# Routed expert layer: gate and up products by Strassen's seven half-size products, with the tokens stationary

## The chip, the cores and the metric

One core of a Trainium2 chip runs the whole program. The metric is the device time of that core in microseconds (us). The kernel before took 2194.54 us, the median of 3 runs (2191.77 to 2197.46).

## The reference, cut to what matters

The program is one inference step of a two-layer trunk on 256 context tokens ("prompt") and 1024 latent tokens ("sample") of width 1024, in float32. Layer 0 mixes tokens by attention and a short convolution, layer 1 by a Fourier transform. Each layer ends with the same kind of expert layer, and the change lies there: 16 experts each choose their best tokens, 128 of the sample and 32 of the prompt, run a SwiGLU of hidden width 512 on them, and add the weighted rows back.

```
def expert_choice_ffn(x, w_router, w_gate, w_up, w_down):
    aff = softmax(x @ w_router)                  # per token, over 16 experts
    g, idx = top_k(aff.T, cap)                   # cap = 2 * n_tokens / 16
    xe = x[idx]                                  # (16, cap, 1024)
    hid = silu(xe @ w_gate) * (xe @ w_up)        # (16, cap, 512)
    ye = (hid @ w_down) * g                      # (16, cap, 1024)
    out = zeros.at[idx].add(ye)
```

It is run once for the prompt and once for the sample; both share an expert's weights (2 MB each of gate, up and down).

## The kernel before, in words

`experts` (L1809) is one stage, run once per layer. Each engine has its own list of instructions, written out by hand in program order; semaphores are the only coupling, and no planner is involved. What an engine has not issued yet waits behind what it is waiting at.

Fetching: GpSimd gathers the 128 sample rows of an expert by an indirect DMA (L1912), and the prompt rows of four experts together (128 rows, L1907). TensorE turns them with the identity (`turn_prompt` L1949, `turn_sample` L1962) into two PSUM banks `tp`, four 128x128 blocks each; VectorE applies the modulation, a multiplication and an addition per half (L2051, L2057, L2064, L2067), and writes `h_t`: 8 blocks of 128 channels by 160 slots, 128 sample tokens and then 32 prompt tokens. Turn number n waits until turn n-2 has been read by VectorE (`tp_kept`).

Gate and up (`up_part`, L1970): the stationary operand is a 128x128 block of weights, the moving one is `h_t`, 160 columns; 4 blocks of hidden columns j, each 8 blocks deep for gate and 8 for up. The hidden values come out already transposed, channels on partitions. ScalarE takes the SiLU (L2035), VectorE multiplies by up (L2046). While j runs on TensorE, j-1 is on ScalarE and VectorE. The next expert's rows are turned between the j.

Down: `down_sample` (L1994) has the 128 tokens stationary and two halves of 512 weight columns moving, 8 matmuls per expert. `down_prompt` (L1982) does the prompts of four experts at the end of such a batch, with 32-column stationary tiles, one expert in each quarter of the array. VectorE weights the rows (L2073, L2080), GpSimd adds them into DRAM by accumulating indirect DMAs (L1917, L1924). The prompt rows of the last four experts are instead added by a one-hot matmul (`add_up_rows`, L2004), VectorE (L2092) and a plain store.

Every float32 matmul stands as two instructions in the profile, every transpose as one.

Weights: SyncE loads gate and up of expert e once the products of e-2 are done (two buffers each), then down (four buffers, `Buffers.DOWN`).

## Time and profile before

| | us |
|---|---|
| median of 3 runs | 2194.54 |
| profiled execution, its own time | 2183.69 |
| span of the profile | 2181.9 |
| TensorE matmul busy in it | 2027.1 |
| weight loads (overlap with matmuls) | 1430.7 |
| VectorE busy | 863.0 |
| ScalarE busy | 470.3 |

The page gives each engine's busy time, then the chain of work that ended last; the other views list groups of instructions, stretches of time, or instructions in order of time. In a timeline, TensorE's matmuls are pipelined: the listed length of a matmul includes the time in which it drains while the next runs, so the rate is read from the distance between starts. A tile form as 128*64 means 128 rows by 64 stationary columns of the array.

### The profile page before, as it was taken

The numbers are of one execution on the slowest core, as the hardware profiler recorded it, in microseconds if no ns is written. First come the engines' busy times: TensorE is split into PE (matmuls) and PEld (weight loads), VectorE is DVE, ScalarE is ACT, GpSimd is POOL, SyncE is SP. The second block draws the span as 40 slices with busy tenths as digits, with TensorE's granted clock in tenths as the row PEclk, the third lists the DMA queues.
The fourth block names the chain that finished last, engine by engine and source line by source line (L and its number), as shares of the span: only waits on it lengthen the run. The fifth ranks groups of instructions, "written<-read, shape, count | busy, mean of one in ns | idle before, by whom it ended". The sixth has DMA issues, their size and how long they took to land. (4 is left out here: it accounts for less than half of the span.)

```text
span 2181.9 us, 27610 instructions
## 1 busy us (share of the span) xinstructions
PE 2027.1 (93%) x11515; PEld 1430.7 (66%) x11515; DVE 863.0 (40%) x1810; ACT 470.3 (22%) x929; POOL 154.6 (7%) x147
## 2 busy tenths in 40 slices
PE   5999999979999999999799999995998499999998
PEld 2776777755666665443587878783444387878785
DVE  2245445455666664337222222222657522222221
ACT  1222222126665563113000000001222200000000
POOL 0000000000000000001111111111000101111110
PEclk9999999989999999998899999997898699999999
DMA  9201111048444323753767878776221797878782
GB/s 354 94 29 44 43 43 41 25 104 290 176 172 168 136 98 122 264 173 135 268 234 258 305 258 305 248 227 216 99 97 58 277 330 251 302 260 302 261 283 61
DMA packets 159085, 404.29 MB, mean 185 GB/s; under 512 B 12561, under 2 KB 30664, under 8 KB 152818
## 3 DMA queue, kind: packets, MB, share of 16 engines
q1 hardware_dynamic: 142370, 344.30, 43.9%
q0 software_dynamic: 16592, 58.24, 9.3%
q8 instruction: 91, 1.49, 0.3%
q14 instruction: 32, 0.26, 0.0%
HBM read 339.46 MB, written 63.05 MB: 184 GB/s over the span
## 5 line engine op out<-in xcount | busy, mean ns | idle before, releaser
L1970 PE MATMUL experts_gu<-experts_h_t,shared_w_gate 128*128 128x160 f32 x2048 | 303.0, 302 | 4.1 <-issue 4.1
L1970 PEld LDWEIGHTS experts_gu<-experts_h_t,shared_w_gate 128*128 128x128 f32 x2048 | 289.1, 192 | 19.1 <-issue 19.1
L1970 PE MATMUL experts_gu<-experts_h_t,shared_w_up 128*128 128x160 f32 x2048 | 299.7, 300 | 0.0
L1970 PEld LDWEIGHTS experts_gu<-experts_h_t,shared_w_up 128*128 128x128 f32 x2048 | 285.8, 191 | 0.0
L2046 DVE TENSOR_TENSOR experts_hid<-experts_act,experts_gu 128x160 f32<-128x160 f32 x128 | 41.2, 322 | 478.9 <-ACT experts_act L2035 478.9
L1994 PE MATMUL experts_dn<-shared_w_down,experts_hid 128*128 128x512 f32 x512 | 225.9, 594 | 0.0
L523 PE MATMUL proj_cv<-proj_h_t,proj_w_in 128*128 128x256 f32 x960 | 212.4, 379 | 2.6 <-DVE proj_h_t L720 2.6
L2035 ACT ACTIVATE experts_act<-experts_gu 128x160 f32<-128x160 f32 x128 | 38.8, 303 | 813.0 <-PE experts_gu L1970 813.0
L523 PEld LDWEIGHTS proj_cv<-proj_h_t,proj_w_in 128*128 128x128 f32 x960 | 181.8, 191 | 28.6 <-issue 4.7
L1994 PEld LDWEIGHTS experts_dn<-shared_w_down,experts_hid 128*128 128x128 f32 x512 | 94.9, 190 | 113.7 <-issue 113.7
L1008 PE MATMUL attn_sc<-attn_keys_s,attn_q_s 96*128 96x512 f32 (+1 forms) x384 | 154.7, 539 | 3.8 <-DVE attn_pr_t L1141 2.8
L1123 DVE TENSOR_REDUCE attn_least<-attn_sc 128x1 f32<-128x512 f32 (+1 forms) x192 | 109.7, 599 | 101.7 <-PE attn_sc L1008 101.7
L1008 PEld LDWEIGHTS attn_sc<-attn_keys_s,attn_q_s 96*128 96x128 f32 x384 | 67.7, 189 | 90.8 <-issue 64.3
L1074 ACT ACTIVATE attn_pr<-attn_sc,attn_neg 128x1280 f32<-128x1280 f32 x64 | 84.9, 1327 | 128.0 <-DVE attn_neg L1125 128.0
L1081 ACT ACTIVATE attn_pr<-attn_pr,attn_inv 128x512 f32<-128x512 f32 (+2 forms) x144 | 106.3, 785 | 3.5 <-DVE attn_inv L1131 3.5
L516 PE MATMUL proj_lp<-proj_w_in,proj_h_t 128*128 128x384 f32 (+1 forms) x320 | 93.6, 452 | 3.3 <-DVE proj_h_t L720 3.3
L516 PEld LDWEIGHTS proj_lp<-proj_w_in,proj_h_t 128*128 128x128 f32 x320 | 61.6, 193 | 33.3 <-issue 4.9
L1141 DVE COPY attn_pr_t<-attn_sc 128x512 f32<-128x512 f32 x128 | 82.6, 686 | 1.7 <-PE attn_sc L1022 1.7
L1022 PE MATMUL attn_sc<-all_ident,attn_pr 128*128 128x128 f32 x640 | 80.7, 273 | 0.1
L1022 PEld LDWEIGHTS attn_sc<-all_ident,attn_pr 128*128 128x128 f32 x640 | 74.0, 141 | 6.8 <-ACT attn_pr L1081 0.5
L1043 PE MATMUL attn_o<-attn_pr_t,attn_vals_s 128*64 128x128 f32 x1280 | 76.9, 275 | 0.6 <-DVE attn_pr_t L1141 0.6
L1043 PEld LDWEIGHTS attn_o<-attn_pr_t,attn_vals_s 128*64 128x64 f32 x1280 | 69.2, 137 | 6.0 <-issue 5.2
(412 smaller groups left out, 2111.0 us busy)
## 6 DMA issues: line engine op xcount, KB each, us to landing
shared_w_gate<-w_gate_l SPq DMA_DIRECT2D x32, 2048.0 KB, 9.5
shared_w_up<-w_up_l SPq DMA_DIRECT2D x32, 2048.0 KB, 17.3
shared_w_down<-w_down_l SPq DMA_DIRECT2D x32, 2048.0 KB, 22.3
attn_w_mod<-w_mod_l SPq DMA_DIRECT2D x40, 1024.0 KB, 6.6
proj_w_in<-w_in_l SPq DMA_DIRECT2D x3, 2048.0 KB, 19.8
proj_x<-x POOLq DMA_DIRECT2D x10, 512.0 KB, 4.2
shared_w_down<-x SPq DMA_DIRECT2D x10, 512.0 KB, 4.5
layer_room_a<-w_mod_l SPq DMA_DIRECT2D x4, 1024.0 KB, 10.2
```

The lines of the kernel that those rows point to most:

```text
L516: last = pe.matmul(lp[:, base:base + hi - lo], h_t[n // 2 % 2][:, k, cols], w_in[:, k, lo:hi], start=(k == 0), stop=(k == KD - 1))
L523: last = pe.matmul(cv[bank][:, j * PAIR:(j + 1) * PAIR], w_in[:, k, base + j * P:base + (j + 1) * P], h_t[p % 2][:, k, :], start=(k == 0), ...
L1008: pe.matmul(sc[b][:, lo:hi], q_s[tile % 2][:, h * P:(h + 1) * P], keys_s[:, h, lo:hi], start=True, stop=True).then_inc(s_full, 1)
L1022: last = pe.transpose(sc[b][:, m * P:(m + 1) * P], pr[b][:, m * P:(m + 1) * P], per.ident[:])
L1043: last = pe.matmul(o_ps[VH * side:VH * (side + 1), base:base + width], vals[:, m, h * VH:(h + 1) * VH], pr_t[n % 4][:, m * width:(m + 1) * ...
L1074: act.activation(pr[b][:], sc[b][:, 0:K], ACT.Exp, bias=neg[b][:, 0:1], scale=-1.0, accum_out=total[b][:, 0:1]).then_inc(p_ready, 1)
L1081: act.activation(pr[b][:, lo:hi], pr[b][:, lo:hi], ACT.Copy, scale=inv[b][:, a:a + 1]).then_inc(p_scaled, 1)
L1123: ch.add(dve.tensor_reduce(least[:, k:k + 1], sc[b][:, lo:hi], AX.X, ALU.min))
L1141: dve.tensor_copy(pr_t[n % 4][:, lo:hi], sc[n % 2][:, lo:hi]).then_inc(v_kept, 1)
L1970: last = pe.matmul(gu[j % 2][:, m * SLOTS:(m + 1) * SLOTS], w[u][:, k, j * P:(j + 1) * P], h_t[u][:, k, :], start=(k == 0), stop=(k == KD ...
L1994: last = pe.matmul(dn[half][:], hid[i][:, k, 0:CAP_S], wd[i][:, k, cols], start=(k == 0), stop=(k == KF - 1))
L2046: dve.tensor_tensor(hid[e % BATCH][:, j, :], act_sb[j % 2][:], gu[j % 2][:, SLOTS:2 * SLOTS], ALU.mult).then_inc(hid_ready, 1)
```

## The change

The two factors are cut in halves: the 128 tokens into tokens 0 to 63 (`LOW`) and 64 to 127 (`HIGH`), the 1024 channels into two halves of 4 blocks, and gate | up as one 1024-column matrix into gate and up. Seven products of half size with sums and differences (Winograd's form of Strassen) take the place of eight. The stationary operand is now 64 tokens, the moving one 512 weight columns; two products run at a time, one in array columns 0 to 63 and one in 64 to 127 (`pair`). The seventh product is cut in two halves of 256 columns, so that it too fills both column halves.

- VectorE forms four sums of 128x2048 weights per expert (t1 to t4, into the two down buffers that are given up: `Weights.DOWN` is 2) and four sums of 128x256 tokens (s1 to s4). `third_sum` (t3) and `fourth_sum` (t4) have the form of the two sums shown; t4 waits for the third pair of the expert before, t3 for its fourth.
- ScalarE copies partial products out of PSUM, in part from one half of the partitions to the other, and VectorE adds them.
- Hidden values now have tokens on partitions, so TensorE turns them (`turn_hidden`, `turn_hidden_prompt`), and ScalarE copies them back, before the down product.
- Prompts go expert by expert: gate and up with 32 tokens stationary in each of the four column quarters, each quarter 256 weight columns; down alike; each expert's prompt rows are added by a DMA of 128 quarter rows, indices `at_q`. `add_up_rows` and its loads are gone.
- The loads of down wait for the down products of two experts before.

The core of the diff (lines taken out stand in the listing above):

```diff
+        dve.tensor_scalar(per.at_q[:], self.banks[0][:, 4:4 + NE], 4.0, self.quarter[:], ALU.mult, ALU.add)
+        dve.tensor_copy(per.g_q[:], self.banks[0][:, 4 + NE:4 + 2 * NE])
...
+        first_add, second_add = row(1)[:, 0:FF], row(1)[:, FF:2 * FF]
+        ys = [row(2 + u) for u in range(2)]
+        yp = [row(4)[:, u * QUARTER:(u + 1) * QUARTER] for u in range(2)]
...
+        s_t = s.sb("s_t", [P, 4, HALF_K, HALF_S])
+        g_sb, u_sb, hid = s.sb("g_sb", [P, FF]), s.sb("u_sb", [P, FF]), s.sb("hid", [P, FF])
+        hid_t, act_p, hid_pt = s.sb("hid_t", [P, KF, CAP_S]), s.sb("act_p", [P, QUARTER]), s.sb("hid_pt", [P, KF * CAP_P])
+        s1, s2, s3, s4 = (s_t[:, m, :, :] for m in range(4))
+        t1, t2 = (weights.down[2][:, 2 * m:2 * m + 2, :].rearrange("p a (b f) -> p (a b) f", b=2) for m in range(2))
+        t3, t4 = (weights.down[3][:, 2 * m:2 * m + 2, :].rearrange("p a (b f) -> p (a b) f", b=2) for m in range(2))
...
+                for e in range(2, NE):
+                    sp.wait_ge(gp_full, e - 1)
+                    weights.load_gate_up(sp, e)
+                    sp.wait_ge(dp_full, e - 1)
                     weights.load_down(sp, e)
...
+                    pool.wait_ge(yp_ready, e + 1)
                     wait(pool, yp_out, 16 * e)
...
+                    pool.indirect_dma_start(prompt_out, bass.IndirectOffsetOnAxis(per.at_q[:, e:e + 1], 0), yp[e % 2], None,
...
+                def pair(low, high):
+                    for k in range(HALF_K):
+                        for out, stationary, moving, fresh in (low, high):
+                            last = pe.matmul(out, stationary[:, k, :], moving[:, k, :], start=(fresh and k == 0), stop=(k == HALF_K - 1),
+                                             skip_group_check=True)
+                            if out is low[0]:
+                                low_last = last
+                    return low_last, last
...
+                def prompts(e, lo, hi):
                     u = e % 2
...
+                    for k in range(lo, hi):
+                        for q in range(4):
+                            w, cols = (wg, wu)[q // 2][u], slice(q % 2 * QUARTER, (q % 2 + 1) * QUARTER)
+                            last = pe.matmul(gp[q * CAP_P:(q + 1) * CAP_P, 0:QUARTER], h_t[u][:, k, CAP_S:SLOTS], w[:, k, cols],
+                                             start=(k == 0), stop=(k == KD - 1), skip_group_check=True)
+                    return last
...
+                def products(e):
+                    u = e % 2
+                    head, tail = slice(0, HALF_K), slice(HALF_K, KD)
+                    a11, a12 = h_t[u][:, head, LOW], h_t[u][:, tail, LOW]
+                    a22 = h_t[u][:, tail, HIGH]
+                    b11, b21, b22 = wg[u][:, head, :], wg[u][:, tail, :], wu[u][:, tail, :]
+                    pe.wait_ge(wgu_in[u], 32 * (e // 2 + 1))
+                    pe.wait_ge(hs_ready, 2 * (e + 1))
+                    pe.wait_ge(sums_ready, 4 * (e + 1))
+                    pe.wait_ge(t1_ready, e + 1)
+                    wait(pe, hid_t_ready, 2 * e)
+                    low, high = pair((yq[LOW, :], s1, t1, True), (zp[HIGH, :], a11, b11, True))
+                    low.then_inc(y_full, 1)
+                    high.then_inc(z_full, 1)
+                    pe.wait_ge(hp_ready, e + 1)
+                    wait(pe, hid_p_ready, e)
+                    prompts(e, 0, HALF_K)
+                    pe.wait_ge(t2_ready, e + 1)
+                    pe.wait_ge(z_kept, 4 * e + 1)
+                    pe.wait_ge(y_moved, e + 1)
+                    low, high = pair((yq[LOW, :], s4, b22, False), (zp[HIGH, :], s2, t2, False))
+                    low.then_inc(y_full, 1)
+                    high.then_inc(z_full, 1)
+                    pe.wait_ge(t4_ready, e + 1)
+                    wait(pe, yp_ready, e)
+                    low, high = pair((zp[LOW, 0:FF // 2], a22, t4[:, :, FF // 2:FF], True), (xq[HIGH, 0:FF // 2], a22, t4[:, :, 0:FF // 2], True))
+                    high.then_inc(x4_full, 1)
+                    pe.wait_ge(t3_ready, e + 1)
+                    pe.wait_ge(z_kept, 4 * e + 2)
+                    low, high = pair((xq[LOW, :], a12, b21, True), (zp[HIGH, :], s3, t3, False))
+                    low.then_inc(x2_full, 1)
+                    high.then_inc(z_full, 1)
+                    prompts(e, HALF_K, KD).then_inc(gp_full, 1)
+                def turn_hidden(e):
+                    pe.wait_ge(hid_ready, e + 1)
+                    for j in range(KF):
+                        last = pe.transpose((zp, yq)[j // 2][:, j % 2 * P:(j % 2 + 1) * P], hid[:, j * P:(j + 1) * P], per.ident[:])
+                        if j % 2:
+                            last.then_inc(hid_full, 1)
+                def turn_hidden_prompt(e):
+                    pe.wait_ge(hid_p_ready, e + 1)
+                    for j in range(2):
+                        last = pe.transpose(xq[:, j * HALF_S:(j + 1) * HALF_S], hid_p[HIGH, j * P:(j + 1) * P], per.ident[HIGH, HIGH])
+                    last.then_inc(hid_p_full, 1)
+                def down_sample(e, half):
+                    cols = slice(half * BANK, (half + 1) * BANK)
+                    wait(pe, ys_ready, 2 * (e - 1) + half + 1)
+                    for k in range(KF):
+                        if half == 0 and k % 2 == 0:
+                            pe.wait_ge(hid_t_ready, 2 * e + k // 2 + 1)
+                        last = pe.matmul(dn[half][:], hid_t[:, k, :], wd[e % 2][:, k, cols], start=(k == 0), stop=(k == KF - 1))
+                    last.then_inc(dn_full, 1)
+                def down_prompt(e):
+                    pe.wait_ge(hid_pt_ready, e + 1)
+                    for k in range(KF):
+                        at = HALF_S * (k % 2) + CAP_P * (k // 2)
+                        for q in range(4):
+                            last = pe.matmul(dp[q * CAP_P:(q + 1) * CAP_P, :], hid_pt[:, at:at + CAP_P], wd[e % 2][:, k, q * QUARTER:(q + 1) * QUARTER],
+                                             start=(k == 0), stop=(k == KF - 1), skip_group_check=True)
+                    last.then_inc(dp_full, 1)
                 for half in range(2):
...
+                    products(e)
+                    if ends_batch(e) and e + 1 < NE:
+                        for half in range(2):
+                            turn_prompt(e // BATCH + 1, half)
+                    if e + 1 < NE:
+                        turn_sample(e + 1, 0)
+                        if not ends_batch(e):
+                            turn_sample(e + 1, 1)
+                    turn_hidden(e)
+                    if ends_batch(e) and e + 1 < NE:
+                        turn_sample(e + 1, 1)
+                    pe.wait_ge(wd_in[e % 2], 16 * (e // 2 + 1))
+                    down_sample(e, 0)
+                    turn_hidden_prompt(e)
+                    down_sample(e, 1)
+                    down_prompt(e)
...
+                    act.wait_ge(z_full, 3 * e + 1)
+                    wait(act, gate_ready, e)
+                    act.activation(first_add[LOW, :], zp[HIGH, :], ACT.Copy).then_inc(z_kept, 1)
+                    act.wait_ge(y_full, 2 * e + 1)
+                    wait(act, up_ready, e)
+                    act.activation(yq[HIGH, :], yq[LOW, :], ACT.Copy).then_inc(y_moved, 1)
+                    act.wait_ge(z_full, 3 * e + 2)
+                    act.activation(second_add[LOW, :], zp[HIGH, :], ACT.Copy).then_inc(z_kept, 1)
+                    act.wait_ge(x4_full, e + 1)
+                    act.activation(xq[HIGH, FF // 2:FF], zp[LOW, 0:FF // 2], ACT.Copy).then_inc(x4_moved, 1)
+                    act.wait_ge(z_full, 3 * e + 3)
+                    act.activation(first_add[HIGH, :], zp[HIGH, :], ACT.Copy).then_inc(z_kept, 1)
+                    act.activation(second_add[HIGH, :], zp[HIGH, :], ACT.Copy).then_inc(z_kept, 1)
+                    act.wait_ge(gate_ready, e + 1)
+                    act.activation(g_sb[:], g_sb[:], ACT.Silu).then_inc(silu_ready, 1)
+                    act.wait_ge(gp_full, e + 1)
+                    wait(act, hid_p_ready, e)
+                    act.activation(act_p[HIGH, :], gp[LOW, 0:QUARTER], ACT.Silu).then_inc(act_p_ready, 1)
+                    wait(act, dn_full, 2 * e)
+                    for half in range(2):
+                        act.wait_ge(hid_full, 2 * e + half + 1)
+                        act.activation(hid_t[:, 2 * half:2 * half + 2, :].rearrange("p k c -> p (k c)"), (zp, yq)[half][:, 0:2 * P],
+                                       ACT.Copy).then_inc(hid_t_ready, 1)
+                    act.wait_ge(hid_p_full, e + 1)
+                    wait(act, dp_full, e)
+                    act.activation(hid_pt[:], xq[:, 0:KF * CAP_P], ACT.Copy).then_inc(hid_pt_ready, 1)
...
+                def first_sum(e):
+                    if e >= NE:
+                        return
+                    _, b12, _ = weight_blocks(e)
+                    dve.wait_ge(wgu_in[e % 2], 32 * (e // 2 + 1))
+                    wait(dve, y_full, 2 * e - 1)
+                    dve.tensor_tensor(t1, b12, wg[e % 2][:, 0:HALF_K, :], ALU.subtract).then_inc(t1_ready, 1)
+                def second_sum(e):
+                    if e >= NE:
+                        return
+                    _, _, b22 = weight_blocks(e)
+                    dve.wait_ge(t1_ready, e + 1)
+                    wait(dve, z_full, 3 * e - 1)
+                    dve.tensor_tensor(t2, b22, t1, ALU.subtract).then_inc(t2_ready, 1)
...
+                    a11, a12, a21, a22 = (h_t[u][:, rows, cols] for cols in (LOW, HIGH) for rows in (head, tail))
+                    dve.wait_ge(hs_ready, 2 * (e + 1))
+                    wait(dve, z_full, 3 * e)
+                    dve.tensor_tensor(s1, a21, a22, ALU.add).then_inc(sums_ready, 1)
+                    dve.tensor_tensor(s3, a11, a21, ALU.subtract).then_inc(sums_ready, 1)
+                    dve.wait_ge(sums_ready, 4 * e + 1)
+                    dve.tensor_tensor(s2, s1, a11, ALU.subtract).then_inc(sums_ready, 1)
...
+                def hidden(e):
+                    dve.wait_ge(x2_full, e + 1)
+                    dve.wait_ge(x4_moved, e + 1)
+                    dve.wait_ge(z_kept, 4 * e + 3)
+                    dve.tensor_tensor(g_sb[:], xq[:], first_add, ALU.add).then_inc(gate_ready, 1)
+                    dve.wait_ge(z_kept, 4 * e + 4)
+                    dve.wait_ge(y_full, 2 * e + 2)
+                    dve.wait_ge(y_moved, e + 1)
+                    dve.tensor_tensor(u_sb[:], yq[:], second_add, ALU.add).then_inc(up_ready, 1)
+                    dve.wait_ge(silu_ready, e + 1)
+                    dve.wait_ge(up_ready, e + 1)
+                    wait(dve, hid_full, 2 * e)
+                    dve.tensor_tensor(hid[:], g_sb[:], u_sb[:], ALU.mult).then_inc(hid_ready, 1)
+                def hidden_prompt(e):
+                    dve.wait_ge(act_p_ready, e + 1)
+                    wait(dve, hid_p_full, e)
+                    dve.tensor_tensor(hid_p[HIGH, :], act_p[HIGH, :], gp[HIGH, 0:QUARTER], ALU.mult).then_inc(hid_p_ready, 1)
+                def rows_prompt(e):
+                    dve.wait_ge(dp_full, e + 1)
+                    wait(dve, yp_out, 16 * (e - 1))
+                    dve.scalar_tensor_tensor(out=yp[e % 2], in0=dp, scalar=per.g_q[:, e:e + 1], in1=gate_p,
                                              op0=ALU.mult, op1=ALU.mult).then_inc(yp_ready, 1)
...
+                    first_sum(e + 1)
+                    hidden(e)
+                    second_sum(e + 1)
+                    hidden_prompt(e)
+                    if ends_batch(e) and e + 1 < NE:
+                        for half in range(2):
+                            modulate_prompt(e // BATCH + 1, half)
+                    place_prompt(e + 1)
                     for half in range(2):
...
+                        modulate_sample(e + 1, half)
+                    rows_sample(e, 0)
+                    token_sums(e + 1)
+                    fourth_sum(e + 1)
+                    rows_sample(e, 1)
+                    third_sum(e + 1)
+                    rows_prompt(e)
```

## Rows read from the trace of the kernel before

**Rows 1.** The page, busy time, share of the span and instructions of each engine.

```profile
PE 2027.1 (93%) x11515; PEld 1430.7 (66%) x11515; DVE 863.0 (40%) x1810; ACT 470.3 (22%) x929; POOL 154.6 (7%) x147
```

**Rows 2.** Stretches: length; busy us of PE, PEld, DVE, ACT, POOL; clock, DMA share, GB/s.

```profile
1062.60:1498.05 435.45, 435.45 (x2705) 353.53 (x2706) 97.71 (x186) 19.41 (x64) 54.60 (x42) 0.99 0.77 266
1732.30:2168.44 436.14, 434.11 (x2704) 352.24 (x2705) 99.60 (x189) 19.40 (x64) 55.76 (x43) 0.99 0.76 263
```

**Rows 3.** Timeline, TensorE, one ordinary expert: start us, length us, instruction, count.

```profile
1131.30 2.34 PE L1970 MATMUL experts_gu<-experts_h_t,shared_w_up 128*128 128x160 f32 x16
1133.47 0.60 PE L1962 MATMUL experts_tp<-all_ident,rest_room_b 128*128 128x128 f32 x4
1133.91 7.03 PE L1994 MATMUL experts_dn<-shared_w_down,experts_hid 128*128 128x512 f32 x16
1140.78 2.34 PE L1970 MATMUL experts_gu<-experts_h_t,shared_w_gate 128*128 128x160 f32 x16
```

**Rows 4.** The same timeline, TensorE, around the prompts' down products.

```profile
1159.48 0.60 PE L1962 MATMUL experts_tp<-all_ident,rest_room_b 128*128 128x128 f32 x4
1160.01 7.07 PE L1982 MATMUL experts_dp<-shared_w_down,experts_hid 128*32 128x512 f32 x64
1167.02 7.13 PE L1994 MATMUL experts_dn<-shared_w_down,experts_hid 128*128 128x512 f32 x16
1173.99 1.25 PE L1970 MATMUL experts_gu<-experts_h_t,shared_w_gate 128*128 128x160 f32 x8
```

**Rows 5.** Timeline of the attention, TensorE, 64-column stationary tiles.

```profile
502.16 1.08 PE L1043 MATMUL attn_o<-attn_pr_t,attn_vals_p 128*64 128x256 f32 x8
503.18 2.42 PE L1008 MATMUL attn_sc<-attn_keys_s,attn_q_s 96*128 96x512 f32 x6
```

**Rows 6.** Groups of instructions by line and shape: count, busy us, mean ns, idle before.

```profile
L2067 DVE TENSOR_TENSOR experts_h_t<-experts_h_t,all_shift_l 128x512 f32<-128x512 f32 x64 | 44.3, 692 | 2.2
L1682 DVE TENSOR_TENSOR shared_w_down<-shared_w_down 128x1024 f32<-128x1024 f32 x5 | 6.1, 1225 | 0.2
L2057 DVE TENSOR_TENSOR experts_h_t<-experts_hp_t,all_shift_l 128x256 f32<-128x256 f32 x32 | 13.4, 418 | 0.1
L2080 DVE SCALAR_TENSOR_TENSOR experts_ys<-experts_dn,all_g_s,experts_gate 128x512 f32<-128x512 f32 x32 | 24.0, 751 | 77.0 <-PE experts_dn L1994 77.0
L1652 ACT ACTIVATE mix_stage<-mix_acc 128x512 f32<-128x512 f32 x16 | 9.4, 595 | 19.9 <-PE mix_acc L1570 19.9
L1088 ACT ACTIVATE attn_pr_t<-attn_sc 128x256 f32<-128x256 f32 x64 | 23.9, 373 | 1.0 <-PE attn_sc L1022 1.0
```

**Rows 7.** Timeline, ScalarE and VectorE, after a gate and up product.

```profile
1133.67 0.30 ACT L2035 ACTIVATE experts_act<-experts_gu 128x160 f32<-128x160 f32 x1 [4.48 <-PE experts_gu L1970]
1134.01 0.32 DVE L2046 TENSOR_TENSOR experts_hid<-experts_act,experts_gu 128x160 f32<-128x160 f32 x1 [2.80 <-ACT experts_act L2035]
```

**Rows 8.** DMA issues of layer 0's experts: count, KB each, median us to landing.

```profile
shared_w_up<-w_up_l SPq DMA_DIRECT2D x14, 2048.0 KB, 17.4
shared_w_down<-w_down_l SPq DMA_DIRECT2D x14, 2048.0 KB, 23.1
```

**Rows 9.** Timeline, where layer 0's expert stage begins.

```profile
1056.67 1.94 PE L1949 MATMUL experts_tp<-all_ident,shared_w_down 128*128 128x128 f32 x8 [9.96 <-PEq L1471]
1057.79 0.69 DVE L2051 TENSOR_TENSOR experts_hp_t<-experts_tp,all_scale_l 128x512 f32<-128x512 f32 x1 [9.78 <-PE experts_tp L1949]
1062.60 4.61 PE L1970 MATMUL experts_gu<-experts_h_t,shared_w_gate 128*128 128x160 f32 x16 [2.03 <-issue]
```

**Rows 10.** Timeline, where layer 0's expert stage ends and the next begins.

```profile
1499.28 1.54 POOL L1917 DMA_INDIRECT x_sample<-layer_room_a,all_at_s  x1 [29.91 <-DVE layer_room_a L2080]
1510.48 0.32 SPq L2240 DMA_DIRECT2D mix_x_a<-x_sample  x1
```

**Rows 11.** Timeline, TensorE, just after the attention.

```profile
847.62 2.81 PE L1545 MATMUL mix_acc<-layer_room_a,rest_first 128*128 128x512 f32 x6 [3.34 <-PEq L932]
```

**Rows 12.** Stretch around it, columns as in Rows 2.

```profile
840.00:850.00 10.00, 6.01 (x56) 4.13 (x54) 3.53 (x10) 1.36 (x3) 0.00 (x0) 1.00 0.21 42
```

## What the change does to the time, told before it was run

> **What bounds the kernel now.** I read the page first: TensorE is busy 2027.1 us of the 2181.9 us span, the other engines less than half of it [rows 1]. Then the two expert stages by stretches: 435.45 us, of which TensorE is busy 435.45, and 436.14 with 434.11; VectorE has 97.71 us of work there and ScalarE 19.41, at a granted clock of 0.99 [rows 2]. So TensorE sets the time, through what it streams, and it never waits in the loop. The timeline gives rates from start to start [rows 3]: 16 passes of 160 columns take 2.17 us (0.136 each), 4 turns 0.44 (0.109 each), 16 passes of 512 columns 6.87 (0.429 each, so 0.215 for 256). An ordinary expert is 8 x 2.17 + 2 x 0.44 + 6.87 = 25.1 us.
>
> Everything else has room: VectorE 77% idle, and the loads land 17.4 us (gate and up) and 23.1 us (down) after issue [rows 8], against 25 us per expert. The change is thus a trade: TensorE streams less, and hands partial results to two engines that had nothing urgent to do.
>
> **What TensorE streams.** Two things in it depend on narrow tiles running side by side. They do: 64 passes with 32 stationary columns take 7.01 us (four abreast would be 16 x 0.429 = 6.86), and 8 passes of 256 columns with 64 stationary columns take 1.02 us (two abreast 4 x 0.215 = 0.86) [rows 4, 5]. New work per expert, each matmul being two passes:
> - three pairs over all 512 columns, 4 blocks x 2 passes x 0.429 = 3.43 each, and the third pair at 256 columns 1.72: 12.01 us;
> - prompts' gate and up, 8 blocks x 2 passes x 0.215 = 3.44;
> - turns of the next rows 0.87, of the hidden values 0.44, of the prompts' hidden values about 0.2;
> - down 6.87; prompts' down, 4 x 2 x 0.215 = 1.72 (before, 7.01 per four experts: the same).
>
> Sum 25.55 us, against 25.1 + 7.01/4 + 0.87/4 + the switch below = 27.15 per expert on average. That is what the seven products save: 1.9 us less streaming for gate and up, 0.64 us of new turns.
>
> **Switches between tile shapes.** Going to the 32-column tiles and back shows as three small losses [rows 4]: 0.09 us before them (1159.48 + 0.44 to 1160.01), 7.01 - 6.86 = 0.15 in them, 6.97 - 6.87 = 0.10 after; 0.34 for two switches, 0.17 each. The attention's 64-column block loses 1.02 - 0.86 = 0.16 inside alone [rows 5]. The new order has eight switches per expert: into pair 1 (from the prompts' down), to prompts, to pair 2, after pair 4 to prompts, to full-width turns, to the 64-row turns of the prompts' hidden values and back, and to the prompts' down. No row shows 32 columns next to 64 columns (four of the eight) nor the 64-row form. Bounds: 0 and 0.17 each; I take 0.17, since both kinds of narrow tile that the trace has show it. 8 x 0.17 = 1.36 us per expert, before 0.34 per four.
>
> The Trainium skill, TensorEngine Tiling (Array Packing), Key Properties, says that a change of tiling mode drains TensorE, while going from tile to tile does not. The trace's 0.34 us there and back agrees; by the page all eight are to be paid, which is the value taken.
>
> **The chain after pair 4.** Count from its last slot (P). By the rows, ScalarE starts 0.20 us after TensorE's slot ends (1133.47 to 1133.67) and VectorE 0.04 after ScalarE ends [rows 3, 7]. ScalarE copies 512 columns (0.60) to P+0.8; VectorE adds (0.69) to P+1.5; ScalarE's SiLU (0.60, the copy's rate) to P+2.15, the second addition beside it; VectorE multiplies (0.69) to P+2.95; TensorE may turn the hidden values at about P+3.05 [rows 6, 7]. Its cover is the second half of the prompts, 1.72, two switches 0.34, and the next turns 0.87: P+2.95. So 0.1 us is open. Then the first two turns 0.22, hand-over 0.2, ScalarE's copy of 256 columns 0.37, hand-over 0.1 [rows 6]: down starts 0.9 us after the turns began, and 0.44 of that was turning: 0.45 open. Cycle of an ordinary expert: 25.55 + 1.36 + 0.1 + 0.45 = 27.5 us.
>
> The other hand-overs inside the products are covered. Pair 2 waits for two copies of ScalarE (0.2 + 0.6 + 0.6 = 1.4) behind prompts and two switches (2.06); pair 4 for one (0.8) behind pair 3 (1.72).
>
> **Batch ends.** After experts 3, 7 and 11 the new order is: both prompt turns, then `turn_sample(e+1, 0)`, then `turn_hidden(e)`. The third turn needs the PSUM bank of the first, which VectorE empties in `modulate_prompt`, and that is queued behind `hidden` (P+2.95), `second_sum` and `hidden_prompt`. The sum is 128x2048; from 0.692 for 512 and 1.225 for 1024 columns [rows 6] it is 1.225 + 2 x 0.533 = 2.29 us. So: P+5.25, `hidden_prompt` 0.42 to P+5.65, `modulate_prompt` 0.69 to P+6.35, TensorE goes on at P+6.45 instead of P+2.95, and down starts at P+7.75 instead of P+3.95: 3.8 us more, three times a layer.
>
> **VectorE as a whole.** Sums 4 x 2.29 = 9.2, token sums about 1.5, hidden 2.1, modulation 2.75, prompts' placing and product 0.85, rows 2 x 0.75 + 0.45: 18.3 us of 27.5 [rows 6]. Its order holds: `token_sums` is done at P+11, the next pair 1 may start at P+13.3; t4 at P+13.3 (needed about P+22), t3 at P+16.2 (P+24). `first_sum(e+2)` stands before `hidden(e+1)` and needs new weights: issue at about P+1.9, landing 17.4 later [rows 8], sum done at P+21.6; `hidden(e+1)` has its inputs at P+28.3. 6.7 us of slack.
>
> **Edges.** Start of a stage: the first two sums, 4.6 us, stand before the first modulation. VectorE started at 1057.79 and could start at about 1056.65; from there to the first product it was 4.71 + 0.1 us [rows 9]. New: 1056.65 + 4.6 + 4.55 (0.16 of waiting falls away) + 1.5 (token sums) + 0.1 = 1067.4 instead of 1062.60: +4.8. End: the sample rows are issued 1.2 us after down ends (1498.05) and the next stage opens at 1510.48, 11.2 after that issue [rows 2, 10]. Now a second accumulating DMA follows: prompts' down 1.9, VectorE 0.65, behind GpSimd's 1.54 for the sample rows, so issued at down's end + 3.1; about 10.2 to land and open: +0.9. The table changes of the choice (a few instructions of 0.1 to 0.2 us) lie beside the first gather: nothing. The loads removed at the end were beside the sample's DMA: nothing.
>
> **Sum.** Down's end of the last expert, from the first product: 12 x 27.5 + 3 x 31.3 + (27.5 - 1.9) = 449.5 us, before 435.45: +14.1. With the edges +4.8 + 0.9: +19.8 per layer, +39.6 for two. On the profiled execution's own 2183.69 us that is 2223; the median of the runs shown stands 10.9 us higher, and on that it is 2234 us, 1.8% slower.
>
> **Rivals.**
> - *Switches are free* (they overlap with the hand-overs). Cycle 25.55 + 0.45 + 0.45 = 26.45; a layer 12 x 26.45 + 3 x 30.25 + 24.7 = 432.9, with edges +3.1; 2201 us. For: each loss is tenths of a us and has waits beside it. Against: both narrow blocks of the trace lose it.
> - *Late weights.* `first_sum(e+1)` holds up `hidden(e)` once a landing takes 24 us instead of 17.4; above that every us costs a us per expert. Down takes 23.1 behind gate and up [rows 8], and prompt rows now go in pieces of 1 KB. With landings of 26 us, +2 x 30: about 2290. Against: gate and up are now issued alone, down 11 us later.
> - *The clock falls at batch ends.* TensorE idles 3.5 us there. An idle of 3.34 us left the clock at 1.00 [rows 11, 12]; at the stage's begin, after 9.96 us of waiting, 16 passes took 4.61 us instead of 2.34 [rows 3, 9]. Six such losses of 2.3: +14, 2248 us. The Trainium skill, TensorE: Matmul & The Clock Gate (Why this matters for your kernels), wants no long idle gaps between bursts of matmuls; if 3.5 us counts as long, this is what happens.
> - *Faster.* The saved streaming arrives whole: switches free, and turning and multiplying hidden values hidden too (VectorE and ScalarE pipelining their hand-overs), in the place between pair 4 and down, batch ends included. Cycle 25.55, plus 0.87 per batch end: 16 x 25.55 + 2.6 - 1.7 = 409.7, with edges -20 per layer: 2154 us. It decides below a cycle of 26.3 us with batch ends as worked out. Against: the serial chain is three instructions of fixed length plus a copy.
>
> **How the numbers follow.** Forecast 0.57, clock 0.08, late weights 0.13, switches free 0.15, faster 0.07. Within 0.3% (2188 to 2201, about what this measurement can tell from no change) lies a little more than half of the free switches: 0.10; faster 0.07; slower 0.83. The range runs from 2203 (nearly free switches) to 2272 (half of late weights), leaving out about 2 in 10.
>
> **What would show it.** In the profile after: 16 passes of 512 columns with 64 stationary in about 3.43 us per pair; about 0.17 us at each change of form; TensorE idle before the down product about 0.45 us per expert, and 3.5 us before the third turn of a batch end, released by `modulate_prompt`; an ordinary cycle of 27.5 us and a stage of about 450; VectorE around 300 us busy per stage; PEclk 0.9 or more. Wrong if narrow pairs run one after the other (cycle near 40 us), if the cycle is under 26.3, or if TensorE waits for a landing.

## The result, and the profile after

The changed kernel takes 2249.25 us (median of 4 runs, 2242.58 to 2257.99) beside 2196.0 of the kernel before (4 runs, 2191.77 to 2198.36): ratio 1.0247 [1.0208, 1.0286], slower. The forecast was 2234 with a range of 2203 to 2272: the sign and the range held, the point was 15 us low. The profiled execution took 2242.58 us, its span 2240.8, against 2183.69 and 2181.9: +58.9 of span where the steps gave +39.6. The same kernel timed again beside the later experiments (`e8_changed_again`, below) gave 2252.43 and 1.0279 [1.0251, 1.0308].

The page of the changed kernel, to be read against [rows 1]:

```profile
span 2240.8 us, 29928 instructions
PE 2033.8 (91%) x12217; PEld 1104.2 (49%) x12217; DVE 1226.1 (55%) x2078; ACT 596.6 (27%) x1153; POOL 269.0 (12%) x155
```

TensorE is busy about as long as before although it streams less, VectorE 363 us more. Busy time alone doesn't tell why: the stretches do. First and second row: a layer from the first product to the end of down, the counterparts of [rows 2]. Third: an ordinary expert, from its pair 1 to the next. Fourth: one with a batch end. The last two: inside that batch end, before and after TensorE's third turn (four transposes, the first that needs an emptied PSUM bank again). Columns as in [rows 2].

```profile
1064.06:1522.99 458.93, 440.60 (x3025) 190.38 (x3025) 274.88 (x313) 83.78 (x177) 108.71 (x45) 0.98 0.75 245
1768.27:2226.90 458.63, 439.59 (x3025) 190.60 (x3025) 274.98 (x313) 83.76 (x177) 108.17 (x45) 0.99 0.75 243
...
1122.12:1149.74 27.62, 27.17 (x194) 11.58 (x190) 17.55 (x21) 5.14 (x11) 7.50 (x3) 1.00 0.82 270
1149.74:1182.70 32.96, 29.44 (x202) 13.82 (x198) 19.99 (x24) 5.23 (x11) 7.80 (x4) 0.95 0.76 245
1165.00:1170.30 5.30, 1.89 (x25) 1.12 (x16) 5.14 (x7) 1.16 (x3) 0.00 (x0) 1.00 0.59 162
1170.30:1173.80 3.50, 3.39 (x13) 2.96 (x14) 2.93 (x5) 0.75 (x2) 0.00 (x0) 0.52 1.05 401
```

A layer is 23.5 us longer, the ordinary expert 27.62 (forecast 27.5), the batch end 32.96 (forecast 31.3). In the batch end the clock column falls to 0.52 once TensorE goes on, that is to its lower level: TensorE had stood still for 3.52 us.

Where a layer's 458.9 us stand, against the 409.7 of pure streaming (the forecast's figure for the rival "faster"): waits of the ordinary expert 16 x 0.84 = 13.4 (0.27 before the hidden values' turn and 0.57 before down, read below); changes of tile form 16 x 1.23 = 19.7 (what is left of 27.62 - 25.55); batch ends 3 x (5.35 - 0.87) = 13.4 (5.35 is 32.97 - 27.62, and 0.87 of it are the prompts' turns, which the 409.7 has); the first expert 2.8 more than the others. Sum 459.0. The streaming alone would have saved 25.7 us of 435.45; 49 came back. Of these, 2.8 are no news: the kernel before pays as much for its first expert.

The timeline of the ordinary expert after pair 4, whose last slot ends at P = 1136.32 (a slot is the distance from one start to the next; start us, length us, engine, line; in brackets the idle time before and its releaser; prompt products and weight loads left out):

```profile
1136.46 0.59 ACT L2070 ACTIVATE layer_room_a<-experts_zp 64x512 f32<-64x512 f32 x1 [3.10 <-PE experts_zp L1954]
...
1137.18 0.69 DVE L2178 TENSOR_TENSOR experts_g_sb<-experts_xq,layer_room_a 128x512 f32<-128x512 f32 x1 [9.01 <-ACT layer_room_a L2070]
...
1137.91 0.63 ACT L2073 ACTIVATE experts_g_sb<-experts_g_sb 128x512 f32<-128x512 f32 x1 [0.37 <-DVE experts_g_sb L2178]
...
1138.18 1.09 PE L1935 MATMUL experts_tp<-all_ident,rest_room_b 128*128 128x128 f32 x8
...
1138.57 0.69 DVE L2186 TENSOR_TENSOR experts_hid<-experts_g_sb,experts_u_sb 128x512 f32<-128x512 f32 x1
...
1139.32 0.44 PE L2006 MATMUL experts_zp<-all_ident,experts_hid 128*128 128x128 f32 x2
...
1139.85 0.38 ACT L2080 ACTIVATE experts_hid_t<-experts_zp 128x256 f32<-128x256 f32 x1 [0.91 <-PE experts_zp L2006]
...
1140.38 1.10 PE L2022 MATMUL experts_dn<-shared_w_down,experts_hid_t 128*128 128x512 f32 x2 [0.41 <-ACT experts_hid_t L2080]
```

The hidden values are turned at P+3.00 (forecast 3.05) and down starts at P+4.06 (forecast 3.95). TensorE's cover, the next rows' turns, starts at P+1.86; at 0.109 us for each of the eight it ends at P+2.73, not at the forecast P+2.95. So TensorE waits 0.27 us there (forecast 0.1). The four turns of the hidden values end at P+3.49, which leaves 0.57 us before down (forecast 0.45).

The same view at a batch end, P = 1163.93 (VectorE's order is the thing to read):

```profile
1166.19 0.69 DVE L2186 TENSOR_TENSOR experts_hid<-experts_g_sb,experts_u_sb 128x512 f32<-128x512 f32 x1
1166.80 2.28 DVE L2111 TENSOR_TENSOR shared_w_down<-shared_w_up,shared_w_down 128x2048 f32<-128x2048 f32 x1
1169.12 0.42 DVE L2191 TENSOR_TENSOR rest_room_b<-experts_act_p,experts_gp 64x256 f32<-64x256 f32 x1
1169.57 1.29 DVE L2152 TENSOR_TENSOR experts_hp_t<-experts_tp,all_scale_l 128x512 f32<-128x512 f32 x2
1170.41 1.09 PE L1935 MATMUL experts_tp<-all_ident,rest_room_b 128*128 128x128 f32 x4 [3.52 <-DVE experts_hp_t L2152]
...
1171.29 0.63 PE L2006 MATMUL experts_zp<-all_ident,experts_hid 128*128 128x128 f32 x2
...
1173.00 1.44 PE L2022 MATMUL experts_dn<-shared_w_down,experts_hid_t 128*128 128x512 f32 x2
```

The third turn comes at P+6.48 (forecast 6.45), released by `modulate_prompt`, which stood behind the 2.28 us sum. From there the four turns take 0.88 us instead of 0.44, and down starts at P+9.07 instead of the forecast P+7.75.

The timeline of the stage's begin, the counterpart of [rows 9]:

```profile
1052.99 2.29 DVE L2103 TENSOR_TENSOR shared_w_down<-shared_w_up,shared_w_gate 128x2048 f32<-128x2048 f32 x1 [8.49 <-PEq L1476]
1055.31 2.29 DVE L2111 TENSOR_TENSOR shared_w_down<-shared_w_up,shared_w_down 128x2048 f32<-128x2048 f32 x1
...
1064.06 1.08 PE L1954 MATMUL experts_yq<-shared_w_down,experts_s_t 128*64 128x512 f32 x1 [3.77 <-DVE experts_s_t L2147]
```

From the opening (the first turn on TensorE) to the first product it is 11.07 us in both layers, 5.93 before: +5.1 (forecast +4.8). The product's length of 1.08 us instead of 0.64 is again the low clock: pair 1 takes 5.53 us (1064.06 to 1069.59) instead of 3.59.

The loads, DMA issues of layer 0's experts as in [rows 8]:

```profile
shared_w_gate<-w_gate_l SPq DMA_DIRECT2D x14, 2048.0 KB, 9.0
shared_w_up<-w_up_l SPq DMA_DIRECT2D x14, 2048.0 KB, 14.1
shared_w_down<-w_down_l SPq DMA_DIRECT2D x14, 2048.0 KB, 11.0
x_sample<-layer_room_a,all_at_s POOLq DMA_INDIRECT x15, 11.1
x_prompt<-rest_room_b,all_at_q POOLq DMA_INDIRECT x14, 8.1
```

They land sooner than before (up 17.4, down 23.1 there). "Late weights" did not happen.

The part before the expert stages, which the change leaves nearly as it was, is not the same from profile to profile: the first expert stage opens at 1056.7 us in the kernel before and between 1053.0 and 1069.3 in the nine profiles after it. In the two profiles compared here it came out even by chance: 3.7 us less ahead of layer 0's experts, 3.7 us more between its next stage's opening and layer 1's experts.

### The profile page after: what moved, and what is told of

It is laid out like the page before. It is cut to its first block and busy times, and to the rows that moved or that the text cites. A ratio compares the mean times of both kernels' runs of the same rounds, so it can differ in the third digit from the quotient of the medians.

```text
span 2240.8 us, 29928 instructions
## 1 busy us (share of the span) xinstructions
PE 2033.8 (91%) x12217; PEld 1104.2 (49%) x12217; DVE 1226.1 (55%) x2078; ACT 596.6 (27%) x1153; POOL 269.0 (12%) x155
## 5 line engine op out<-in xcount | busy, mean ns | idle before, releaser
L2022 PE MATMUL experts_dn<-shared_w_down,experts_hid_t 128*128 128x512 f32 x512 | 238.2, 608 | 10.4 <-ACT experts_hid_t L2080 10.4
L1954 PE MATMUL experts_zp<-shared_w_down,experts_s_t 128*64 128x512 f32 x512 | 231.8, 595 | 0.0
L2022 PEld LDWEIGHTS experts_dn<-shared_w_down,experts_hid_t 128*128 128x128 f32 x512 | 93.8, 194 | 111.4 <-issue 109.2
L1954 PE MATMUL experts_yq<-shared_w_down,experts_s_t 128*64 128x512 f32 x256 | 120.0, 613 | 7.5 <-DVE experts_s_t L2147 7.5
L1965 PE MATMUL experts_gp<-shared_w_up,experts_h_t 128*32 128x256 f32 x1024 | 122.9, 382 | 0.0
L1965 PE MATMUL experts_gp<-shared_w_gate,experts_h_t 128*32 128x256 f32 x1024 | 122.9, 382 | 0.0
L1954 PE MATMUL experts_zp<-shared_w_gate,experts_h_t 128*64 128x512 f32 x256 | 120.1, 613 | 0.0
L1954 PE MATMUL experts_yq<-shared_w_up,experts_s_t 128*64 128x512 f32 x256 | 116.7, 598 | 0.0
L1954 PE MATMUL experts_xq<-shared_w_gate,experts_h_t 128*64 128x512 f32 x256 | 115.1, 592 | 0.0
L2103 DVE TENSOR_TENSOR shared_w_down<-shared_w_up,shared_w_gate 128x2048 f32<-128x2048 f32 x32 | 73.4, 2293 | 57.9 <-PE experts_yq L1954 25.5
## 6 DMA issues: line engine op xcount, KB each, us to landing
proj_w_in<-w_in_l SPq DMA_DIRECT2D x3, 2048.0 KB, 19.3
```

Source lines behind the costliest of these rows:

```text
L1954: last = pe.matmul(out, stationary[:, k, :], moving[:, k, :], start=(fresh and k == 0), stop=(k == HALF_K - 1), skip_group_check=True)
L1965: last = pe.matmul(gp[q * CAP_P:(q + 1) * CAP_P, 0:QUARTER], h_t[u][:, k, CAP_S:SLOTS], w[:, k, cols], start=(k == 0), stop=(k == KD - 1), ...
L2022: last = pe.matmul(dn[half][:], hid_t[:, k, :], wd[e % 2][:, k, cols], start=(k == 0), stop=(k == KF - 1))
L2103: dve.tensor_tensor(t1, b12, wg[e % 2][:, 0:HALF_K, :], ALU.subtract).then_inc(t1_ready, 1)
```

## The experiments

My theory: the time is form changes, the chain behind pair 4, and at batch ends VectorE's order plus the clock. The rivals: the form changes are free and something else fills the 2 us per expert; the VectorE sums slow everything (by load or by memory traffic) rather than by their place; the loads of weights. The first four ran beside one set of runs of the kernel before (2188.89 us, 7 runs), the other four beside another (2190.68, 23 runs). Ratios are to the kernel before. "Cycle" is from pair 1 of an expert to pair 1 of the next.

### e1: VectorE's order at batch ends

```diff
-                    second_sum(e + 1)
-                    hidden_prompt(e)
                     if ends_batch(e) and e + 1 < NE:
                         for half in range(2):
                             modulate_prompt(e // BATCH + 1, half)
+                    second_sum(e + 1)
+                    hidden_prompt(e)
```

> VectorE's list alone is changed: at a batch end modulate_prompt stands ahead of second_sum and hidden_prompt. Theory (the third turn waits for VectorE behind second_sum, and TensorE's idle time there lets the clock fall): the third turn starts 3.7 to 3.8 us after the last pair's end instead of 6.5, TensorE's idle time there falls from 3.5 to about 0.9 us, the six falls of the clock go, a batch-end expert takes about 28.5 to 29 us instead of 32.8, the whole 6 x 4 = 24 us less than the changed kernel: ratio to before about 1.013. Rival (the wait is for the bank but the clock falls anyway): 6 x 2.7 = 16 us less, and PEclk still dips three times a layer. Rival (the wait is for the gathered rows): no change, ratio 1.025.

Measured: 2227.79 us, 1.017 [1.0141, 1.0200]. The batch end as a stretch, and TensorE's timeline in it:

```profile
1165.68:1194.40 28.72, 27.98 (x203) 12.46 (x199) 18.65 (x23) 5.14 (x11) 7.51 (x3) 1.00 0.84 277
```

```profile
1181.74 1.09 PE L1935 MATMUL experts_tp<-all_ident,rest_room_b 128*128 128x128 f32 x8
1183.57 0.63 PE L1935 MATMUL experts_tp<-all_ident,rest_room_b 128*128 128x128 f32 x4 [0.74 <-DVE experts_hp_t L2152]
1184.03 0.38 PE L2006 MATMUL experts_zp<-all_ident,experts_hid 128*128 128x128 f32 x2
```

All six batch ends take 28.72 instead of 32.69 to 32.97, the idle time is 0.74 instead of 3.52, the clock stays at 1.00, and ordinary experts are unchanged at 27.62. Same instructions, same load: it is the place of the sum (and of the 0.42 us `hidden_prompt` moved with it), with what it did to the clock. The ratio came out 0.4% above the expected 1.013, which was counted from 1.0247. Counted from the 1.0279 that the changed kernel had when timed again (e8), the 25 us by the cycles give 1.0165, well inside the interval. In the execution that was profiled the part before the experts ended late besides (the stage opened at 1069.3 us).

### e2: two more form changes

```diff
-                    prompts(e, 0, HALF_K)
+                    prompts(e, 0, HALF_K - 1)
...                                              # after pair 2
+                    prompts(e, HALF_K - 1, HALF_K)
```

> One of the four first blocks of the prompts' gate and up is moved from between pairs 1 and 2 to between pairs 2 and 3: the same matmuls, but two more changes of tile shape per expert (64 to 32 columns and back). Theory (a change between 32 and 64 columns costs 0.15 to 0.17 us like one from full width): an ordinary expert takes 27.62 + 0.30 to 0.34 = 27.9 to 28.0 us, +10 us in all against the changed kernel, ratio to before about 1.029. Rival (only changes to and from full width cost, the rest are hand-overs): 27.62 us, no change.

Measured: 2263.64 us, 1.0348 [1.0317, 1.0379]. An ordinary expert, a batch end of 31.83 and one of 34.25 us:

```profile
1135.78:1163.73 27.95, 27.50 (x195) 11.59 (x191) 17.54 (x21) 5.13 (x11) 7.50 (x3) 1.00 0.83 267
1163.73:1195.56 31.83, 28.31 (x202) 12.47 (x199) 19.81 (x24) 5.14 (x11) 7.80 (x4) 1.00 0.79 255
1279.41:1313.66 34.25, 30.74 (x203) 14.25 (x199) 20.00 (x24) 5.23 (x11) 7.80 (x4) 0.90 0.71 236
```

The same work in another order: 27.95 - 27.62 = 0.33 for two changes, 0.165 each, between 32 and 64 columns, which no row of before had shown. "Switches are free" falls. (The expected ratio of 1.029, again counted from 1.0247, was low by as much as in e1.) The Trainium skill, TensorEngine Tiling (Array Packing), Key Properties, has each change of mode drain TensorE; by that rule all changes are paid, and these two were.

The two batch ends have the same idle time before the third turn (3.52 and 3.51 us) and separate what the forecast lumped: 31.83 - 27.95 = 3.88 for the wait and the extra turns (forecast 3.8), and 2.4 for a clock that then fell for 6.8 us. Three of this kernel's six batch ends lost the clock, two for 6.8 us and one for 3.4 (33.23, so 1.4 us); three did not. Of the changed kernel's, all six did, for 3.4 us each: 32.97 - 27.62 - 3.88 = 1.5 us in four of them, 1.2 and 1.3 in two of layer 1 (32.69, 32.76), where the clock fell 0.4 to 0.5 us before TensorE went on.

### e3: a quarter of each weight sum

Three quarters of every summed weight are left stale, so this kernel's outputs mean nothing; its times do.

```diff
-                    dve.tensor_tensor(t2, b22, t1, ALU.subtract).then_inc(t2_ready, 1)
+                    dve.tensor_tensor(t2[:, 0:1, :], b22[:, 0:1, :], t1[:, 0:1, :], ALU.subtract).then_inc(t2_ready, 1)
...                                              # t1, t3 and t4 alike
```

> The four weight sums cover one of their four blocks (128x512 instead of 128x2048 elements), so three quarters of the summed weights are stale and the outputs mean nothing; everything else is as in the changed kernel. Theory (TensorE's list sets an ordinary expert, VectorE's sums count only at the edges): ordinary expert unchanged at 27.6 us; batch end about 1.6 us less waiting, idle time 1.9 us, no fall of the clock, so 32.8 becomes about 29.8; start of a stage 2 x 1.6 = 3.2 us less; in all 6 x 3 + 2 x 3.2 = 24 us less, ratio about 1.013. If VectorE's sums are also what stretches GpSimd's accumulating DMA issues (3.27 us now, 1.56 before), those fall to 1.6 to 2. Rival (VectorE's load or its memory traffic is the bound): the ordinary expert gets shorter by 1 us or more.

Measured: 2229.69 us, 1.018 [1.0148, 1.0212]. Ordinary expert, first batch end of the layer, second:

```profile
1134.02:1161.64 27.62, 27.17 (x196) 11.58 (x192) 11.41 (x20) 5.13 (x11) 4.35 (x4) 1.00 0.84 271
1161.64:1193.02 31.38, 29.46 (x204) 13.26 (x200) 12.62 (x22) 5.13 (x11) 4.33 (x4) 0.95 0.79 259
1275.88:1305.78 29.90, 27.98 (x204) 12.46 (x200) 12.62 (x22) 5.14 (x11) 4.34 (x4) 1.00 0.82 271
```

VectorE's work per expert falls from 17.55 to 11.41 us and the ordinary expert stays at 27.62 to the hundredth. So neither VectorE's load nor its memory traffic slows TensorE in the ordinary expert; the sums cost only where they stand ahead of something urgent: at batch ends (idle 1.92 us instead of 3.52) and at the stage's begin (opening to first product 7.88 instead of 11.07). Both batch ends idle for 1.92 us; the first loses the clock and costs 1.48 more, in both layers alike, while the second and third keep it. That is the cleanest price of one 3.4 us fall, and it missed the expectation, which had no fall at 1.9 us.

### e4: the stage's begin, t2 behind the first modulation

```diff
                 first_sum(0)
-                second_sum(0)
...                                              # modulate_prompt
+                second_sum(0)
```

> At the start of a stage second_sum(0) stands after token_sums(0) instead of ahead of the first modulation. Theory: the first product starts 2.3 us earlier in each layer, 4.6 us in all, ratio to before about 1.0225 against 1.0247; the second pair does not wait, since t2 is ready 2.4 us after the first pair starts. Rival (the start waits for gathers, loads or the clock instead): no change.

Measured: 2247.92 us, 1.0266 [1.0239, 1.0294]. Opening to first product is 8.75 us instead of 11.07, but the first expert takes 31.18 and 31.08 instead of 30.44 and 29.91: of 2.3 us about 1.6 and 1.1 are left. Pair 2 does not wait. The loss is in pair 1, which takes 6.27 us instead of 5.53 in layer 0: it starts earlier, but the clock comes back no earlier, so that more of it runs at the lower level (5.4 us of low clock from the first product on, 4.0 in the changed kernel). The expected ratio of 1.0225 was not seen: the interval starts at 1.0239, and the times can't tell the gain from nothing.

### e5: e1, and a little more cover behind pair 4

One more block of the prompts' products, and the next rows' second turn, are moved behind pair 4 and behind the hidden values' turn.

```diff
-                    prompts(e, 0, HALF_K)
+                    prompts(e, 0, HALF_K - 1)
...                                              # after pair 4
-                    prompts(e, HALF_K, KD).then_inc(gp_full, 1)
+                    prompts(e, HALF_K - 1, KD).then_inc(gp_full, 1)
...                                              # turn_sample(e + 1, 1) now always behind turn_hidden(e)
-                    if ends_batch(e) and e + 1 < NE:
+                    if e + 1 < NE:
                         turn_sample(e + 1, 1)
```

> On top of the batch-end order of the first experiment: one of the four first prompt blocks moves behind pair 4, and the second turn of the next rows moves behind the turns of the hidden values. No work is added or taken out. Theory (after pair 4 a serial chain of copy, addition, SiLU, product, turn, copy ends 4.0 us later whatever TensorE does meanwhile, so 0.43 us of work moved under it is free): ordinary expert 27.15 to 27.2 us instead of 27.62, batch end about 28.4; 32 x 0.45 = 14 us less than the first experiment, ratio to before about 1.010. Rival (the openings are hand-over times of TensorE itself that come with every turn and copy): 27.6 us, no change.

Measured: 2211.4 us, 1.0107 [1.0079, 1.0135], as expected. Ordinary 27.20 (-0.42: the wait before down falls from 0.57 to 0.13 us), batch end 28.46, body (first product to the end of down) 440.0 and 440.4.

### e6: all prompts behind pair 4, their down product of e-1 behind pair 1

```diff
-                    pe.wait_ge(hp_ready, e + 1)
-                    wait(pe, hid_p_ready, e)
-                    prompts(e, 0, HALF_K)
+                    if e:
+                        down_prompt(e - 1)
...                                              # after pair 4
-                    prompts(e, HALF_K, KD).then_inc(gp_full, 1)
+                    prompts(e, 0, KD).then_inc(gp_full, 1)
...                                              # turn_hidden(e) before the next rows' turns, turn_hidden_prompt(e) behind both halves of down; on VectorE
-                    second_sum(e + 1)
-                    hidden_prompt(e)
...
+                    hidden_prompt(e)
...                                              # token_sums
+                    second_sum(e + 1)
```

> TensorE's order per expert: pair 1, the prompts' down product of the expert before, pairs 2 to 4, all eight prompt blocks of gate and up, turns of the hidden values, turns of the next rows, down, turns of the prompts' hidden values; second_sum moved behind token_sums, modulate_prompt ahead of hidden_prompt. Six changes of tile shape instead of eight, and everything after pair 4 longer than the serial chain. Theory: 27.62 - 0.33 (two changes) - 0.6 (both openings) = 26.7 us for an ordinary expert, about 27.6 at a batch end, stage body 16 x 26.7 + 3 x 0.9 + 2.8 (cold start) = 432.7 us against 458.8 now and 435.5 before; with the start of the stage 5.1 us and the end 0.2 us later than before, +2.5 us per layer: ratio to before about 1.002 (between 0.999 and 1.006). Rival (the chain or VectorE's list, now with its sums later, becomes the bound): an ordinary expert stays above 27.2 us.

Measured: 2185.66 us (12 runs), 0.9978 [0.9961, 0.9994]. Its page's busy row, its ordinary and its batch-end stretch, and the timeline between prompts and down:

```profile
PE 2010.9 (92%) x12217; PEld 1105.9 (51%) x12217; DVE 1229.2 (56%) x2078; ACT 596.1 (27%) x1153; POOL 253.3 (12%) x155
```

```profile
1103.29:1129.67 26.38, 26.38 (x193) 11.76 (x192) 17.64 (x21) 5.14 (x11) 6.64 (x3) 1.00 0.86 280
1156.05:1183.66 27.61, 27.52 (x202) 12.59 (x200) 17.95 (x23) 5.21 (x12) 6.84 (x3) 1.00 0.90 291
```

```profile
1121.07 0.44 PE L2007 MATMUL experts_zp<-all_ident,experts_hid 128*128 128x128 f32 x2
...
1121.57 1.04 PE L1935 MATMUL experts_tp<-all_ident,rest_room_b 128*128 128x128 f32 x8
...
1122.44 1.88 PE L2023 MATMUL experts_dn<-shared_w_down,experts_hid_t 128*128 128x512 f32 x4
```

TensorE is busy 26.38 of 26.38 us. Two form changes are gone and the chain behind pair 4 is covered by 3.6 us of prompts: no bracket of idle time is left, neither before the hidden values' turn nor before down. The body is 426.5 and 426.6 us, 8.9 and 7.5 below the kernel before. The begin still costs +5.1 per layer. From the stage's opening to down's end that leaves -3.8 and -2.4 us; the medians say 2185.66 against 2190.68. It beats the kernel before by 0.2%, in an interval that lies just below 1, and the changed one by 3%.

It did better than expected (26.7 us for an ordinary expert, ratio 1.002): 27.62 - 26.38 = 1.24, of which the two form changes were to give 0.33 and the waits 0.6. The waits were 0.84, as read above, which leaves 0.40 for the two changes and so 0.2 each: the sample's down with the 64-row turns takes 7.22 us instead of 7.49, and the prompts' gate and up, now in one block, 3.59 instead of 3.73. The first expert costs 1.4 to 1.5 us more than the others instead of 2.8.

### e7: e6, and the first expert's t1 and t2 made in the stage before

```diff
-                first_sum(0)
-                second_sum(0)
+                dve.wait_ge(weights.early, 2)
...                                              # at the end of the stage before
+                weights.sum_first(dve)          # t1, then t2, as first_sum and second_sum make them
```

> The kernel of the experiment before, and the first two weight sums of expert 0 are made at the end of the stage before, where VectorE waits 8.5 us for the first gather. Theory: the first product starts 4.6 us earlier in each layer, at 6.4 us after the stage opens (5.97 in the kernel before), the cold start costs up to 1 us more; 7 to 9 us less than the experiment before, ratio to before about 0.998 (0.995 to 1.002). Rival (the stage then opens later, since the sums hold up the end of the stage before in layer 1, where the weights land late): less than 4 us in all.

Measured: 2184.56 us (12 runs), 0.9970 [0.9953, 0.9987]; intervals overlap with e6's. Opening to first product falls by 3.4 us, to 7.68 and 7.66, not by the 4.6 of the two sums (5.93 of the kernel before and 1.5 of token sums are 7.4 already, so the expected 6.4 could not be reached), and layer 0's first expert takes 29.03 instead of 27.74. What is left, about 5.5 us for both layers by the cycles, does not show in the medians (1.1 us). The traces say where it went: the stages open later. The sums now stand beside the two gathers that the stage's opening waits for, and GpSimd takes longer to issue them:

```profile
1048.07 2.28 DVE L1809 TENSOR_TENSOR shared_w_down<-shared_w_up,shared_w_gate 128x2048 f32<-128x2048 f32 x1
1048.79 2.47 POOL L1393 DMA_INDIRECT shared_w_down<-xh_prompt,all_at_p  x1 [1.28 <-DVE all_at_s L1385]
1050.38 2.29 DVE L1811 TENSOR_TENSOR shared_w_down<-shared_w_up,shared_w_down 128x2048 f32<-128x2048 f32 x1
1051.56 1.97 POOL L1394 DMA_INDIRECT shared_w_down<-xh_sample,all_at_s  x1 [0.30 <-issue]
```

In e6 the same two issues take 1.03 and 0.98 us. TensorE's wait for the opening grows from 9.93 to 11.76 us in layer 0 and from 9.53 to 11.02 in layer 1. That takes 3.3 of the 5.5 us; the other 2.2 lie inside the noise of the medians. The first expert's 29.03 goes with the clock, which is at its lower level for 5.5 us from the first product on (2.9 in e6). The expectation's rival ("the stage then opens later, less than 4 us in all") had the size right; its reason, weights that land late, is not what the trace shows.

### e8: the changed kernel again

No edit.

> The changed kernel as it is, to have its time on the same chip as the other three: ratio to before 1.0247 again within 0.003, ordinary expert 27.62 us, batch ends 32.7 to 33 us, six falls of the clock of 3.4 us. Should the ratio come out 0.3% away, the part before the experts (1053 to 1069 us in the profiles so far) varies between executions and not the expert stages.

Measured: 2252.43 us, 1.0279 [1.0251, 1.0308]. Cycles 30.58, 27.62, 27.62, 32.97 and so on, the clock fell at six batch ends of six. The expert stages repeat to 0.3 us per layer. The ratio is 0.0032 above the first, a hair outside the expected 0.003; the larger part comes from the times of the kernel before (2196.0 and 2190.68), and the two intervals overlap.

## Why the prediction was right, and what it left out

- **Streaming, narrow tiles abreast.** Right. Pair 1 takes 3.59 us with its change of form (3.43 + 0.17), and e6's 26.38 is the forecast's 25.55 of work plus 0.83 that falls to six changes.
- **0.17 us for each form change.** Nearly right. The two changes between 32 and 64 columns that e2 adds, a kind that no row had shown, cost 0.165 each. The eight together cost 1.23 us where the forecast had 1.36, and e6's six 0.83, 0.14 each on average. No run varied the 64-row form alone, so these averages are not the price of each kind.
- **The chain behind pair 4.** Its two points were right to 0.1 us (P+3.00 and P+4.06 for 3.05 and 3.95), the wait was not: 0.84 us where the forecast had 0.55, mostly because the cover ended 0.22 us sooner. The ordinary cycle came out only 0.12 low since the form changes were 0.13 cheaper, an error the other way and so luck. e5 and e6 show the wait to be a lack of cover, since it shrinks and goes when work is moved behind pair 4.
- **Batch ends.** The wait was right (3.52 idle; third turn at P+6.48 for 6.45; +3.88 for +3.8). The step that failed here is the dismissal of the clock. The forecast had an idle time of 3.34 us with the clock at 1.00 [rows 11, 12] and gave the fall a chance of 0.08. It fell six times of six, at 1.2 to 1.5 us (forecast 2.3 if it fell): 8.3 us in two layers. One row of an idle time that is 5% shorter is no bound from above. That rival's own time, 2248 us, lies 1 us from the median; that too is luck, since its falls were priced too high and the first expert, below, was in no sum.
- **The body's sum.** A second failing step: the old body of 435.45 us begins with a cold expert (1062.60 to 1090.52 is 27.92, against 25.1), and the new body was built of 16 warm ones. Its own first expert took 30.44 and 29.91 instead of 27.62: 2.8 and 2.3 us. In layer 0 pair 1 at the low clock is 1.9 of this. The other 0.9 is the hidden values' turn at P+3.94 instead of P+3.00: ScalarE's first SiLU stands behind a table load of 1.28 us (at 1081.43), and VectorE's multiplication waits for it. In the kernel before, that load stands at the stage's opening (1056.63), where nothing waits for it.
- **VectorE as a whole.** It had the room: 17.55 us of work per expert for the forecast's 18.3.
- **Edges.** Begin right (+5.1 for +4.8). The end was 0.15 and 0.44 us longer, not 0.9: the prompt rows land 8.1 us after issue, I had let them take about 10.
- **Late weights.** Not seen. VectorE waited for a landing before t1 in 4 of 32 cases (15.6 us in all, two of them in the first expert of a layer), and the one in an ordinary expert that stands out, 1.25 us at 1330.4, left its cycle at 27.63. No run delayed a landing.

The 19.3 us by which the profile is longer than the forecast: clock 8.3; first experts 5.1; the ordinary cycle 0.12 x 32 = 3.8; the wait at batch ends 6 x 0.08 = 0.5; layer 1's base (I used layer 0's 435.45 for both, its own was 434.1) 1.3; two slow experts of layer 1 0.7; begins +0.6; ends -1.2; sum 19.1. Those two experts take 27.97 us instead of 27.62 in every profile of this order. One VectorE instruction of the chain behind pair 4 starts 0.36 us late in each (the first addition at 1901.53, the multiplication at 2134.73); why is open. With the chain covered (e6) all ordinary cycles are 26.38.

What stays open: why the clock fell at six batch ends of six in one kernel and three of six in e2 at an idle time that differs by 0.01 us, and at 1.92 us of idle time in only the first batch end of each layer (e3). Idle time alone does not decide it, and neither does the moment when TensorE goes on: the clock fell between 1.5 us before it (e2: at 1298.93, TensorE went on at 1300.40) and 1.2 us after it (e4: at 1418.01, TensorE went on at 1416.82). No run varied what TensorE does before the gap.

## What to carry to other kernels

Fewer multiplications on a bound engine are worth what remains after the changes of tile form (about 0.15 us each here) and after the chain through the other engines that the new form needs; count both before the saved streaming. Here 25.7 us of saving per layer became a loss of 23.5 by waits, form changes and batch ends, and an order that bunched tiles of one form and put long independent work behind the last product (e6) took back 32 of the 49. An instruction that is long and not urgent belongs behind the short ones that a bound engine waits for: moving one 2.3 us sum, and a 0.42 us product with it, gave up to 4.25 us per batch end, 1.5 of which was the clock. What stands beside the new place counts too: e7 moved two sums beside two gathers and lost there half of what it gained.

## What the runs showed of the hardware that I had not expected

GpSimd's accumulating DMAs became slower to issue: 1.54 us for the sample rows before [rows 10], 3.37 now, and 1.78 once VectorE's sums are cut to a quarter. The line of that issue, its durations in ns as least, median and most, in the changed kernel and in e3:

```profile
L1908 POOL DMA_INDIRECT x_sample<-layer_room_a,all_at_s x16: 1549/3376/3414, 1095.2 to 1524.1; - x16
```

```profile
L1908 POOL DMA_INDIRECT x_sample<-layer_room_a,all_at_s x16: 1549/1776/1816, 1105.7 to 1528.3; - x16
```

The shortest, 1549 ns, is the time of an issue beside which no sum runs, as at the stage's end. The time followed the length of the 128x2048 sums of two operands. Nothing waited for these issues; the two gathers of e7, stretched from 1.03 and 0.98 to 2.47 and 1.97 us, held up a whole stage. The Trainium skill, GPSIMD Engine Reference, Key points, says that GpSimd shares its SBUF interfaces with VectorE and contends with VectorE instructions that have two SBUF inputs. The trace agrees, and has the price: 1.8 us on 1.55. No run separated the sums' two inputs from their length.
